# One encoder layer on eight cores: the turn of the own-row sums, and how the first x and weights arrive

### What is the reference?

```python
h = rmsnorm(x, attn_norm)
q, k, v, xr, yr = split(h @ w_in)                        # 5 x 1024 columns
o_attn = diff_attention(rmsnorm(q), rmsnorm(k), v, rel_bias, lam)
h_rnn = rg_lru_branch(xr, conv, gates)                   # a scan over all tokens
o_rnn = rmsnorm(h_rnn * gelu(yr), rnn_out_norm)
x = x + concat(rmsnorm(o_attn), o_rnn) @ w_out           # 2048 x 2048
x = x + memory_cross_attention(rmsnorm(x), mem, xq_w, xk_w, xv_w, xo_w)
g, u = split(rmsnorm(x, ffn_norm) @ w_gate_up)           # 2 x 5632 columns
x = x + (silu(g) * u) @ w_down
```

### Which lines change?

The turn of every own group but the two of w_down (17 turns: q0, q1, yr0, yr1, four each of or, oa and xo, xq) is done otherwise: ScalarE copies (and scales) the upper 64 partitions of the bank to `accs`, VectorE adds the lower 64 to them, and TensorE transposes the 64 x 512 result in four transposes. The bank is freed by VectorE instead of ScalarE.

At the start, the first weight tile (128 x 512) and the first two tiles of x come in one transfer, `head`, laid side by side; the second weight tile comes behind it. The other x loads are cut so that each is contiguous in HBM. `cols` (the gains and small vectors) is loaded by ScalarE's queue instead of ahead of all on SyncE's. In the first chunk TensorE takes the two products of the high parts as soon as these are there, then those with the low part of the weights, then those with the low part of x. Slots R0 and R7 trade places, and the halves of the first block trade places in it.

```diff
@@
-PLACES = {**{f"R{n}": 64 + 8 * n for n in range(10)}, "R10": 196.875, ...
+PLACES = {"R0": 120, "R7": 64, **{f"R{n}": 64 + 8 * n for n in (1, 2, 3, 4, 5, 6, 8, 9)}, "R10": 196.875, ...
-X_LOADS = {0: (0, 2), 1: (2, 6), 2: (6, 10), 4: (10, 16)}
-X_LOAD_OF = [n for n, (a, b) in enumerate(X_LOADS.values()) for _ in range(a, b, KT)]
+X_LOADS = {0: (KT, 6), 2: (6, 10), 4: (10, KD)}
+X_LOAD_OF = [0] + [n + 1 for n, (a, b) in enumerate(X_LOADS.values()) for _ in range(a, b, KT)]
-        srcT = at(128, "srcT", [P, KD, S])
+        src = at(126, "src", [P, NB + KD * S])
+        head, srcT = src[:, 0:NB + KT * S], src[:, NB:NB + KD * S].rearrange("p (k t) -> p k t", t=S)
@@ helpers
+        def half_of(c):
+            h = ORDER[c][1] % 2
+            return 1 - h if pair_of(c) == pair_of(0) else h
+        def raw_tile(c, k):
+            return src[:, 0:NB] if (c, k) == (0, 0) else raw_of(c)[:, KT - 1 - k if c == 0 else k]
+        def lo_tile(c, k):
+            return lo_of(c)[:, KT - 1 - k if c == 0 else k]
@@ sync engine
-            sp.dma_start(cols[:, :], A["cols"]).then_inc(cols_in, 16)
-                if pair_of(c) in HALVED:
+                if c == 0:
+                    sp.dma_start(head, A["head"]).then_inc(x_in[0], 16)
+                    sp.dma_start(raw_tile(0, 1), A["head_2"]).then_inc(loaded[LOADED[0][0]], 16)
+                elif pair_of(c) in HALVED:
-                    sp.dma_start(srcT[:, a:b, :], A["x"][:, a:b, :]).then_inc(x_in[X_LOAD_OF[a // KT]], 16)
+                    sp.dma_start(srcT[:, a:b, :].rearrange("p k t -> p (k t)"), A[f"x{a}"]).then_inc(x_in[X_LOAD_OF[a // KT]], 16)
@@ TensorE
-            def ready(g, i, c, k):
-                if c in BY_TILE or k == 0:
-                    n = k + 1 if c in BY_TILE else KT
-                    if g == "xr0":
-                        pe.wait_ge(x_lo, KT * i + n)
-                    pe.wait_ge(lo_ready, KT * WIDE_AT[c] + n)
+            def ready(g, i, c):
+                if g == "xr0":
+                    pe.wait_ge(x_lo, KT * (i + 1))
+                pe.wait_ge(lo_ready, KT * (WIDE_AT[c] + 1))
+            def first_wide():
+                for k in range(KT):
+                    hi, lo = w_hi[:, 0, k, :], lo_tile(0, k)
+                    to = [acc[b][:, :] for b, _ in BANKS["xr0"]]
+                    x_h, x_l = ([xT[:, k, o + b * P:o + (b + 1) * P] for b in range(TB)] for o in (0, LO))
+                    pe.wait_ge(hi_ready, k + 1)
+                    pe.wait_ge(x_hi, k + 1)
+                    for b in range(TB):
+                        pe.matmul(to[b], x_h[b], hi, start=k == 0, stop=False)
+                    pe.wait_ge(lo_ready, k + 1)
+                    for b in range(TB):
+                        pe.matmul(to[b], x_h[b], lo, start=False, stop=False)
+                    pe.wait_ge(x_lo, k + 1)
+                    for b in range(TB):
+                        mm = pe.matmul(to[b], x_l[b], hi, start=False, stop=False)
+                return mm
+            def turn_half(to, n):
+                for f in range(4):
+                    mm = pe.transpose(to[:, f * T:(f + 1) * T], accs[0:T, n, f * P:(f + 1) * P], ident[0:T, 0:T])
+                return mm
-                    mm = turn(to, key[1] if kind == "d" else STAGE.index(g) % 2)
+                    if kind == "d":
+                        mm = turn(to, key[1])
+                    else:
+                        mm = turn_half(to, STAGE.index(g) % 2)
@@ ScalarE: to_accs (scales are cut to [0:T] where it is called)
-                act.activation(accs[:, n % 2, :], bank(g)[:, :], ACT.Copy, scale=scale).then_inc(acc_free[BANKS[g][0][0]], 1)
+                act.activation(accs[0:T, n % 2, :], bank(g)[0:T, :], ACT.Copy, scale=scale).then_inc(half_ready, 1)
+            act.dma_start(cols[:, :], A["cols"]).then_inc(cols_in, 16)
+            act.wait_ge(x_in[0], 16)
+            act.activation(w_hi[:, 0, 0], raw_tile(0, 0), ACT.Copy).then_inc(hi_ready, 1)
+            act.wait_ge(cols_in, 16)
+            split_input(0, pair(srcT, 0), x_hi, "attn_norm")
+            act.wait_ge(loaded[LOADED[0][0]], LOADED[0][1])
+            act.activation(w_hi[:, 0, 1], raw_tile(0, 1), ACT.Copy).then_inc(hi_ready, 1)
@@ VectorE (steps(c) calls own_halves(c) first)
+            def add_half(g, scale):
+                n = STAGE.index(g)
+                dve.wait_ge(half_ready, n + 1)
+                b, at = BANKS[g][0][0], accs[0:T, n % 2, :]
+                if scale is None:
+                    dve.tensor_tensor(at, acc[b][T:2 * T, :], at, ALU.add).then_inc(acc_free[b], 1)
+                else:
+                    dve.scalar_tensor_tensor(out=at, in0=acc[b][T:2 * T, :], scalar=scale, in1=at, op0=ALU.mult, op1=ALU.add)\
+                       .then_inc(acc_free[b], 1)
+            def own_halves(c):
+                for i in range(2):
+                    if c == LAST[f"q{i}"] + LEAD:
+                        add_half(f"q{i}", dc(C_R2)[0:T])
+                    if c == LAST[f"yr{i}"] + LEAD:
+                        add_half(f"yr{i}", dc(C_R2)[0:T])
+                for j in range(4):
+                    if c == LAST[f"or{j}"] + LEAD:
+                        add_half(f"or{j}", None)
+                    if c == LAST[f"oa{j}"] + LEAD:
+                        add_half(f"oa{j}", None)
+                    if c == X3_C[j] + 1:
+                        add_half(f"xo{j}", None)
+                if c == LAST["xq"] + LEAD:
+                    add_half("xq", factor("x2")[0:T])
```

More of the change, by code:

```diff
@@ L107 @@
 END = len(ORDER)
-BY_TILE = (0, END - 1)
 AT = {c: n for n, c in enumerate(ORDER)}
@@ L181 @@
 AUX = {key: (n % 2, n // 2) for n, (_, key) in enumerate(STEPS)}
-PLACES = {**{f"R{n}": 64 + 8 * n for n in range(10)}, "R10": 196.875, "R11": 180.75, "R12": 188.75, "R13": 144, "R14": 204.875, "R15": 212.875,
+PLACES = {"R0": 120, "R7": 64, **{f"R{n}": 64 + 8 * n for n in (1, 2, 3, 4, 5, 6, 8, 9)}, "R10": 196.875, "R11": 180.75, "R12": 188.75, "R13": 144, "R14": 204.875, "R15": 212.875,
           "W0": 16, "W1": 24, **{f"X{n}": 32 + 8 * n for n in range(4)}}
@@ L369, in build @@
         aux_done, aux_free = ([sem(f"{n}{i}") for i in range(2)] for n in ("aux_done", "aux_free"))
-        joined = sem("joined")
-        cols_in, x_in, mem_in = sem("cols_in"), [sem(f"x_in{i}") for i in range(len(X_LOADS))], [sem(f"mem_in{i}") for i in range(2)]
+        joined, half_ready = sem("joined"), sem("half_ready")
+        cols_in, x_in, mem_in = sem("cols_in"), [sem(f"x_in{i}") for i in range(len(X_LOADS) + 1)], [sem(f"mem_in{i}") for i in range(2)]
         bias_src_in, small_in, gates_in = sem("bias_src_in"), sem("small_in"), sem("gates_in")
@@ L415, in factor @@
             return rs[:, k:k + 1]
+        def half_of(c):
+            h = ORDER[c][1] % 2
+            return 1 - h if pair_of(c) == pair_of(0) else h
         def raw_of(c):
-            h = ORDER[c][1] % 2
+            h = half_of(c)
             return raw[SLOT[pair_of(c)]][:, KT * h:KT * (h + 1)]
         def lo_of(c):
-            h = ORDER[c][1] % 2
+            h = half_of(c)
             return w_lo[SLOT[pair_of(c)]][:, KT * h:KT * (h + 1)]
+        def raw_tile(c, k):
+            return src[:, 0:NB] if (c, k) == (0, 0) else raw_of(c)[:, KT - 1 - k if c == 0 else k]
+        def lo_tile(c, k):
+            return lo_of(c)[:, KT - 1 - k if c == 0 else k]
         def pair(src, j):
@@ L622, in stationary, with needs @@
                 return xo[:, t, :]
-            def needs(g, i):
+            def needs(g, i, c):
                 if i == 0:
@@ L647, in needs @@
                     pe.wait_ge(mul_done, i // 2 + 1)
-            def ready(g, i, c, k):
-                if c in BY_TILE or k == 0:
-                    n = k + 1 if c in BY_TILE else KT
-                    if g == "xr0":
-                        pe.wait_ge(x_lo, KT * i + n)
-                    pe.wait_ge(lo_ready, KT * WIDE_AT[c] + n)
+            def ready(g, i, c):
[18 more added lines that the diff above has]
+                return mm
             def wide(g, i, c):
+                if c == 0:
+                    return first_wide()
+                ready(g, i, c)
                 hi, lo = w_hi[:, WIDE_AT[c] % RING], lo_of(c)
@@ L660, in wide @@
                     t = GROUPS[g][2][KT * i + k]
-                    ready(g, i, c, k)
                     first, last = i == 0 and k == 0, i == KC - 1 and k == KT - 1
@@ L839, in _ @@
             for c, (g, i) in enumerate(ORDER):
-                needs(g, i)
+                needs(g, i, c)
                 (wide if g in WIDE else own)(g, i, c).then_inc(w_used, 1)
@@ L1076, in steps @@
                         act.wait_ge(own_ready, 1)
-                        to_accs(f"q{i}", dc(C_R2))
+                        to_accs(f"q{i}", dc(C_R2)[0:T])
                     if c == LAST[f"k{i}"] + LEAD:
@@ L1082, in steps @@
                     if c == LAST[f"yr{i}"] + LEAD:
-                        to_accs(f"yr{i}", dc(C_R2))
```

(20 more changed lines are left out.)

### What does the profiler show before the change?

The page is one execution under the profiler, slowest core; times in us unless marked ns, Lnnn a source line. Parts: engine busy times, 40 slices in busy tenths (PEclk is TensorE's granted clock), DMA queues, the critical chain, the costliest instruction groups (busy, mean ns, idle before and its releaser), DMA issues.

```text
span 631.0 us, 6357 instructions; the slowest of 8 cores (622.5 to 631.0 us)
## 1 busy us (share of the span) xinstructions
PE 563.1 (89%) x2530; PEld 299.2 (47%) x2530; DVE 172.3 (27%) x267; ACT 188.1 (30%) x312; POOL 56.8 (9%) x71
## 2 busy tenths in 40 slices
PE   2999999999999999999999999999996776777675
PEld 1776666766666666565743433343431221222121
DVE  2695466485524862134111000000000000000000
ACT  3845684756417662234120100101100000000000
POOL 3030030302301320012002000000000000000000
PEclk9999999999999999999868888888899999999999
DMA  8999999998687899999899999999999999999995
GB/s 242 312 339 339 332 311 333 329 326 263 205 269 246 269 319 316 341 321 333 279 316 335 327 349 342 344 325 324 341 342 339 333 336 334 340 338 338 341 334 196
DMA packets 29093, 198.71 MB, mean 315 GB/s; under 512 B 3288, under 2 KB 4184, under 8 KB 5768
## 3 DMA queue, kind: packets, MB, share of 16 engines
q1 hardware_dynamic: 27792, 195.38, 93.2%
q0 software_dynamic: 752, 2.27, 1.5%
q10 hardware_dynamic: 520, 0.66, 0.3%
HBM read 197.38 MB, written 0.92 MB: 314 GB/s over the span
## 4 chain that ended last, share of the span: by engine, by line
PE 67%; DMA 29%; SPq 1%; ACT 1%; DVE 1%; POOL 1%; issue 1%; DVEq 0%; ACTq 0%
PE acc L678 29%; DMA raw_R<-in_w_gate_up 16%; DMA raw_R<-in_w_down 11%; PE acc L666 10%; PE acc L668 9%; PE acc L667 9%; PE aux L691 3%; DMA raw_R<-in_w_in 2%; PE acc L691 2%; PE aux L702 1%; PE aux L745 1%; PE aux L762 1%; PE aux L770 1%; SPq L495 1%; PE aux L746 1%
## 5 line engine op out<-in xcount | busy, mean ns | idle before, releaser
L678 PE MATMUL acc<-raw_R,x2T 128*64 128x512 f32 x544 | 138.9, 658 | 20.1 <-DMA raw_R<-in_w_gate_up 20.1
L666 PE MATMUL acc<-w_hi,xT 128*128 128x512 f32 x256 | 107.1, 418 | 12.6 <-DVE xT L1188 12.6
L668 PE MATMUL acc<-w_hi,xT 128*128 128x512 f32 x256 | 102.0, 398 | 0.0
L667 PE MATMUL acc<-w_lo_R,xT 128*128 128x512 f32 x256 | 101.9, 398 | 0.0
L1507 DVE TENSOR_TENSOR w_lo_R<-raw_R,w_hi 128x1024 fp32r<-128x1024 f32 x63 | 80.2, 1285 | 77.9 <-ACT w_hi L1163 77.6
L678 PEld LDWEIGHTS acc<-raw_R,x2T 128*64 128x64 f32 x544 | 39.9, 148 | 107.7 <-issue 79.7
L1163 ACT ACTIVATE w_hi<-raw_R 128x1024 fp32r<-128x1024 f32 x63 | 64.5, 1049 | 13.0 <-DMA raw_R<-in_w_in 8.2
L666 PEld LDWEIGHTS acc<-w_hi,xT 128*128 128x128 f32 x256 | 49.2, 192 | 39.4 <-issue 26.7
L1478 DVE TENSOR_TENSOR hT<-gate,acc 128x256 f32<-128x256 f32 x11 | 4.6, 422 | 221.5 <-ACT gate L1137 221.5
L1132 ACT ACTIVATE accs<-acc,rs 128x512 f32<-128x512 f32 x22 | 15.1, 688 | 144.5 <-PE acc L678 144.5
L668 PEld LDWEIGHTS acc<-w_hi,xT 128*128 128x128 f32 x256 | 49.2, 192 | 11.3
(11 more groups left out here) (193 smaller groups left out, 415.6 us busy)
## 6 DMA issues: line engine op xcount, KB each, us to landing
raw_R<-in_w_gate_up SPq DMA_DIRECT2D x64, 1024.0 KB, 32.5
raw_R<-in_w_in SPq DMA_DIRECT2D x39, 1024.0 KB, 22.9
raw_R<-in_w_out SPq DMA_DIRECT2D x16, 1024.0 KB, 7.3
raw_X<-in_w_gate_up SPq DMA_DIRECT2D x16, 1024.0 KB, 32.3
raw_R<-in_w_down SPq DMA_DIRECT2D x15, 1024.0 KB, 33.6
raw_W<-in_w_gate_up SPq DMA_DIRECT2D x8, 1024.0 KB, 31.2
raw_R<-in_xk_w SPq DMA_DIRECT2D x4, 1024.0 KB, 6.3
raw_R<-in_xv_w SPq DMA_DIRECT2D x4, 1024.0 KB, 10.8
```

Of the source, the lines that this page charges most:

```text
L666: pe.matmul(to, x_h, hi[:, k, :], start=first, stop=False)
L667: pe.matmul(to, x_h, lo[:, k, :], start=False, stop=False)
L668: mm = pe.matmul(to, x_l, hi[:, k, :], start=False, stop=last)
L678: mm = pe.matmul(bank(g)[k * T:(k + 1) * T, :], stationary(g, tiles[n]), raw_of(c)[:, k, :], start=i == 0, stop=n >= len(tiles) - KT)
```

### How long did it take before?

| | us |
|---|---|
| time, median of 3 runs (lowest to highest) | 633.0 (630.62 to 674.48) |
| profiled execution: its time / span of its slowest core (core 5) | 632.87 / 631.0 |
| spans of the 8 cores in it | 622.5 to 631.0 |
| TensorE matmul busy on core 5 | 563.1 (89%) |
| VectorE / ScalarE busy | 172.3 (27%) / 188.1 (30%) |
| moved by DMA | 198.71 MB, mean 315 GB/s |

### Did it help?

The kernel now needs 0.9% less time.

| | before | after |
|---|---|---|
| median of 5 runs, us | 633.0 | 627.05 |
| ratio, 95% interval | | 0.991 (0.9888 to 0.9932) |
| profiled execution: time / slowest span | 632.87 / 631.0 | 627.05 / 625.3 (core 7) |
| mean span of the eight cores | 627.7 | 622.5 |
| TensorE matmul busy | 563.1 (89%) | 533.6 (85%) |

The change makes the kernel 0.9% faster, about 5.7 us. In some runs the cores of one die show a lower granted clock and take longer (674.48 and 667.68 us here); the ratios, their intervals and the mean spans over several runs leave those runs out.

The account below looks back on a forecast made before the run. TensorE was taken to bound the kernel first, freeing slots until the end of xv, then the weight stream. Turns 6.7, less 0.6 for stalls, plus 0.9 from the start gave 7.0 us saved: 626.0 us, from 621.5 to 630.5.

Parts of the forecast that it names:

- TensorE bounds the first part, through the slots, and the stream the rest.: Whole kernel: TensorE busy almost without a gap at first, DMA pausing until it frees slots; after xv transfers run without gap.
- about 450 us: Point until which TensorE was said to be busy almost without a gap; from there it waits for weights.
- A turn saves 0.52 us.: Each turn: four transposes at 0.51 us replace a product of 1.03; thirteen ahead of the end of xv give 6.7 us.
- Stalls for the copy and the add take 0.6 us off.: At the turns: VectorE's add follows ScalarE's copy, most turns having two or more chunks between; a few stalls cost 0.6 us.
- The start keeps 0.9 us of more than 2.: First matmul from 12.33 to about 10 us; third chunk's weights are waited for at 17.22, so about 0.9 us lasts.
- What TensorE saves up to the end of xv, near 312 us, moves the rest of the stream and the end forward.: Up to xv's end, savings move the kernel's end forward; later savings, in xo's four turns, return as waiting for weights.
- The pause at the end of xv: At 310 to 320 us: DMA share 0.67, as the next slots open only when TensorE has finished a chunk.

### Why was the prediction nearly right, and the step of it that was not?

The main cause: four transposes of 64 x 128 take TensorE 0.39 us where the product with two stacked identities took 1.03. Ahead of about 225 us the weight stream waits for TensorE to free slots, so there the saving starts loads earlier (between 150 and 225 us the DMA queue of one core waited 64.0 us for chunks on TensorE, and the DMA engines' share was 0.83). With the turns alone changed the ratio to the kernel before was 0.9922 (0.9898 to 0.9945), with the start alone changed 0.9989 (0.9972 to 1.0006), and with both 0.991 (0.9888 to 0.9932) and, in a second set of runs, 0.9899 (0.9878 to 0.9921).

The prediction was 626.0 us, 7.0 us less than before; 627.05 was measured, 5.7 us less by the ratio, and 7.0 lies inside its interval, which ends at 7.1. In part that is luck, as two errors went against each other: TensorE gained 7.8 us up to the end of xv (the last of the groups computed for all 256 tokens) where the sum had 7.0, and of this 5.7 reached the end where the sum had all. Point by point:

- *TensorE bounds the first part, through the slots, and the stream the rest.* Right. The idle time of the DMA engines fell from 27.0 to 21.1 us, and with the four turns behind the end of xv made 7.1 us longer in all the kernel took 622.23 us against 622.92. The border of "about 450 us", up to which TensorE was said to be busy almost without a gap, was read from a core at a granted clock of 0.81. On the six cores at full clock TensorE first waits for the weights of the feed-forward layer at 397 to 404 us, and after the change at 376 to 380.
- *A turn saves 0.52 us.* The saving in TensorE's order was 0.54 us for each turn (7.0 us for 13, between the kernel with only the start changed and the full change). It was reached otherwise: the half transposes take less than the 0.128 us that I read from whole ones, 0.39 us for four, so 0.64 us is saved in most turns. Four of the thirteen save only 0.31 to 0.45 us (one core of each kernel compared), since behind a chunk of the wide products, or behind that of kT and qT, the product with the stacked identities took 0.80 to 0.93 us instead of 1.03 and the transposes started 0.09 us later. That is 1.0 of the 1.3 us by which 7.0 falls short of 13 times 0.64; what the rest is stays open. The Trainium skill, "TensorE: Matmul & The Clock Gate", Terms, has the transpose mode of trn2 as 4 times faster for FP32. Here it was half the instructions, and 2.6 times faster with half the rows as well, so less than that.
- *Stalls for the copy and the add take 0.6 us off.* No such stall shows; what the turns fell short by lies in the turns themselves, as above. VectorE's add took 0.69 to 0.75 us behind a copy of 0.58 to 0.68. TensorE was busy 74.81 of 75 us between 150 and 225 us with it, and 74.88 without. With TensorE's 7.0 us the turns thus gained more in its order than the 6.7 - 0.6 = 6.1 us of the sum.
- *The start keeps 0.9 us of more than 2.* Right in size: the first transposes moved by 1.0 us, and the start alone made the kernel 0.7 us faster, though its interval holds no gain too. The first matmul came at 7.99 us instead of about 10, and TensorE then stood 2.94 us for the second chunk, whose weights landed at 12.8 us.
- *What TensorE saves up to the end of xv, near 312 us, moves the rest of the stream and the end forward.* This step failed. TensorE reached the end of xv 7.8 us earlier (cores of equal clock), and the kernel ended 5.7 us earlier, at most 7.1 by the interval. The pause at the end of xv, which I took for the place where all of it would count, was 2.2 us of idle DMA (mean of eight cores, 300 to 320 us), and the change closed it. The share of 0.67 from which I took it is that of a core at a granted clock of 0.66; the two cores at 0.81 and less idled 3.4 us there and the other six 1.7. Behind 225 us the stream is then full (0.5 us idle up to 600 us), and more speed there has nothing to fill.

What a saving is worth therefore depends on the others. Two groups of turns were put back, one at a time: the eight earliest (81 to 238 us) and the nine later ones, of which five lie between 253 and 294 us, ahead of the end of xv:

| turns that are transposes | TensorE's gain up to the end of xv, us | time, us | mean span of the cores, us |
|---|---|---|---|
| none (only the start changed) | 0 | 627.82 | 623.4 |
| the nine later ones | 2.5 | 626.01 | 621.8 |
| the eight early ones | 4.3 | 623.14 | 618.8 |
| all | 7.0 | 622.92 | 618.7 |

The later turns bring 1.8 us by themselves (1.6 by the mean spans), and 0.2 (0.1) once the early ones are made. The early ones bring 4.7 us (4.6) by themselves and 3.1 (3.1) on top of the later ones. Going by the ratios instead, the last steps are 1.1 and 3.6 us. Together the turns bring 4.9 us (4.7) of TensorE's 7.0. The intervals of the times are 1.0 to 1.4 us to either side, so the single steps are not known better than that.

What bounds the kernel from 225 us on is the rate of the stream. With all eight cores loading it was 335 to 337 GB/s for each core between 320 and 600 us in the first profile of the changed kernel, and 339 to 341 in the second. The Trainium skill, "DMA: Bandwidth & Descriptors", Specifications, puts what HBM gives to one core at about 358 GB/s; the traces show 94 to 95% of that.

Open: why idle time and time don't agree better (7.9 us less idle, 4.9 us less time between the first and the last row of the table), and how much of the start's 0.7 us comes from the merged transfer, from the contiguous loads or from the order of the first products. That was not tried.

### What carries over to other kernels?

Where a stream of loads waits for an engine to free buffers, count the stream's idle time by stretch: it bounds what a faster engine can win, and a saving counts only ahead of idle time that it can fill. A pause that marks the last such place is a budget (here 2.2 us), not a gate through which any saving passes, and several savings share it, so what they bring one by one doesn't add up. Compare the places of a path only between cores of equal clock: here a core at 0.81 moved one by 70 us. To turn a small float32 matrix, a transpose can be much cheaper than a product with an identity, even when another engine must then add the halves, if that engine has the time; here it had, with 0.7 us for each turn.

### What did the runs show of the hardware that I had not expected?

- Transposes of float32, 64 x 128: four in a row took 0.39 us from the first to the next instruction, 0.1 us each, but thirty-two in a row 2.2 us, 0.07 us each.
- Half the partitions save nothing on ScalarE: a copy of 64 x 512 took 0.58 us, of 128 x 512 0.59 us.
- An earlier first matmul did not bring the full pace earlier. On core 7 after the change, with the pause of 2.94 us at 13 to 16 us, matmuls behind it were still 0.43 us apart at 17.07 and 17.49 us (granted clock 0.50 from 16 to 18 us, the level of 1.2 GHz) and 0.23 us apart only from 19.5 us on. On core 6 of the kernel before, whose first matmul came at 10.2 us and which ran through, they were 0.23 us apart from 16.2 us on. Its first ones were 0.43 us apart too, though the rows give a clock of 1.00 there.
